# Cross attention: the prompt's values products from high and low parts of rounded operands

### What is the reference?

```python
q = rmsnorm((xn @ w_xq).reshape(bsz, t, N_HEADS_X, HEAD_DIM_X), xq_norm)
s = jnp.einsum('bqhd,bkhd->bhqk', q, mk).astype(jnp.float32) * (HEAD_DIM_X ** -0.5)
p = jax.nn.softmax(s, axis=-1).astype(mv.dtype)
o = jnp.einsum('bhqk,bkhd->bqhd', p, mv).reshape(bsz, t, N_HEADS_X * HEAD_DIM_X)
return o @ w_xo
```

### What was edited?

The transposed probabilities of prompt units (`XPT`) are written as a rounded high part by the same ScalarE copy; VectorE subtracts it from the PSUM tile into a low part (`XPTL`). Each head's memory values are split likewise once, into `XV`: high by ScalarE, low by VectorE, in units 0, 1, 6 and 11. The values product of a prompt group then has twelve float32r matmuls (two halves of the head's columns, three terms, two blocks of keys) in place of four plain ones. It waits for the low parts, and the transposes of unit u wait until the low part of unit u - 3 has been read out of their bank. Decode groups keep the plain product, through `XPTD`, the same bytes as `XPT`.

```diff
@@ -313,7 +316,10 @@
 
         XKV = [at(f"xkv{h}", [P, 4, 512], F32, o) for h, o in
                enumerate((B0 + 10 * TB, B0 + 12 * TB, B0 + 14 * TB, A0 + 8 * TB))]
-        XPT = [at(f"xpt{r}", [P, 2, 512], F32, W0 + 8192 + 4096 * r) for r in range(2)]
+        XPT = [at(f"xpt_hi{r}", [P, 2, 512], F32R, W0 + 8192 + 4096 * r) for r in range(2)]
+        XPTL = [at(f"xpt_lo{r}", [P, 2, 512], F32R, A0 + 14 * TB + 4096 * r) for r in range(2)]
+        XPTD = [at(f"xpt_dec{r}", [P, 2, 512], F32, W0 + 8192 + 4096 * r) for r in range(2)]
+        XV = [at("xv_hi", [P, 4, 512], F32R, A0 + 10 * TB), at("xv_lo", [P, 4, 512], F32R, A0 + 12 * TB)]
         XS = at("x_scores", [P, 3, 2, NMEM], F32, W0 + 16384)
 
         TH = [at(f"t{i}_hi", [P, 4, HT], F32R, B0 + 2 * i * TB) for i in range(4)]
@@ -592,6 +598,11 @@
         def xcols(u):
             p = u % 5
             return slice(256 * (p % 2), 256 * (p % 2) + 256) if p < 4 else slice(0, P)
+
+        def xlows(u):
+            return 4 * (u // 5) + u % 5
+
+        V_SPLIT = {0: 0, 1: 1, 6: 2, 11: 3}
 
         def xgroup(u):
             return 3 * (u // 5) + (u % 5) // 2, u % 5 in (1, 3, 4)
@@ -1259,7 +1270,7 @@
                 if q >= 2:
                     e.wait_ge(s.x_pv, q - 1)
                 cols = xcols(u)
-                e.activation(XPT[q % 2][:, :, cols],
+                e.activation((XPT if u % 5 < 4 else XPTD)[q % 2][:, :, cols],
                              PS[:, 3 + u % 3, :].rearrange("p (k n) -> p k n", k=2)[:, :, 0:P * xblocks(u)], ACT.Copy)\
                     .then_inc(s.x_pt, 1)
 
@@ -1280,6 +1291,11 @@
                 if u == 3:
                     act_root(e, cnt, 256)
                     cnt.bc += 2
+                if u in V_SPLIT:
+                    h = V_SPLIT[u]
+                    e.wait_ge(xkv_in[h], 64)
+                    e.wait_ge(s.tile_done, S_XO)
+                    e.activation(XV[0][:, h], XKV[h][:, 1], ACT.Copy).then_inc(s.x_vhi, 1)
                 if done is not None:
                     xo_hi(done)
                 done = q if last else None
@@ -1890,12 +1906,28 @@
                     e.tensor_tensor(B[1][:, col:col + w], PS[:, 6 + d, c:c + w], B[0][:, col:col + w].bitcast(F32),
                                     ALU.subtract).then_inc(s.x_olo, 1)
 
+            def xpt_lo(u):
+                q, _ = xgroup(u)
+                cols = xcols(u)
+                e.wait_ge(s.x_pt, u + 1)
+                e.tensor_tensor(XPTL[q % 2][:, :, cols],
+                                PS[:, 3 + u % 3, :].rearrange("p (k n) -> p k n", k=2)[:, :, 0:2 * P],
+                                XPT[q % 2][:, :, cols].bitcast(F32), ALU.subtract).then_inc(s.x_plo, 1)
+
+            def v_lo(h):
+                e.wait_ge(s.x_vhi, h + 1)
+                e.tensor_tensor(XV[1][:, h], XKV[h][:, 1], XV[0][:, h].bitcast(F32), ALU.subtract).then_inc(s.x_vlo, 1)
+
             done = None
             for u in range(N_XU):
                 if u + 3 < N_XU:
                     xmin(u + 3)
                 if u + 2 < N_XU:
                     xnorm(u + 2)
+                if u % 5 < 4:
+                    xpt_lo(u)
+                if u in V_SPLIT:
+                    v_lo(V_SPLIT[u])
                 q, last = xgroup(u)
                 if done is not None:
                     xo_lo(done)
@@ -2540,6 +2572,7 @@
                 e.wait_ge(s.x_p, u + 1)
                 if u >= 3:
                     e.wait_ge(s.x_pt, u - 2)
+                    e.wait_ge(s.x_plo, xlows(u - 2))
                 for b in range(xblocks(u)):
                     for k in range(2):
                         ins = e.transpose(PS[:, 3 + u % 3, 256 * k + b * P:256 * k + (b + 1) * P],
@@ -2557,10 +2590,21 @@
                 if q in (0, 1, 4, 6):
                     e.wait_ge(s.bc_used, cnt.used(cnt.bc))
                     e.wait_ge(s.stat_read, cnt.stat)
+                if g < 2:
+                    e.wait_ge(s.x_plo, 4 * h + 2 * g + 2)
+                    e.wait_ge(s.x_vlo, h + 1)
+                    for d in range(2):
+                        for m, (wt, xt) in enumerate(((XV[0], XPT), (XV[0], XPTL), (XV[1], XPT))):
+                            for k in range(2):
+                                v0 = k * NMEM + d * P
+                                ins = e.matmul(PS[:, 6 + d, 0:w], wt[:, h, v0:v0 + P], xt[q % 2][:, k, 0:w],
+                                               start=(m == 0 and k == 0), stop=(m == 2 and k == 1))
+                    ins.then_inc(s.x_pv, 1)
+                    return
                 for d in range(2):
                     for k in range(2):
                         v0 = k * NMEM + d * P
-                        ins = e.matmul(PS[:, 6 + d, 0:w], XKV[h][:, vv, v0:v0 + P], XPT[q % 2][:, k, 0:w],
+                        ins = e.matmul(PS[:, 6 + d, 0:w], XKV[h][:, vv, v0:v0 + P], XPTD[q % 2][:, k, 0:w],
                                        start=(k == 0), stop=(k == 1))
                 ins.then_inc(s.x_pv, 1)
 
```

More of the change, by code:

```diff
@@ L171, in __init__ @@
         self.x_pt = sem("x_pt")
+        self.x_plo = sem("x_plo")
+        self.x_vhi = sem("x_vhi")
+        self.x_vlo = sem("x_vlo")
         self.x_pv = sem("x_pv")
```

### What does the profiler show before the change?

The page is one execution under the profiler, slowest core; times in us unless marked ns, Lnnn a source line. Parts: engine busy times, 40 slices in busy tenths (PEclk is TensorE's granted clock), DMA queues, the critical chain, the costliest instruction groups (busy, mean ns, idle before and its releaser), DMA issues.

```text
span 1566.0 us, 26810 instructions
## 1 busy us (share of the span) xinstructions
PE 1535.9 (98%) x10992; PEld 1450.5 (93%) x10992; DVE 954.6 (61%) x1339; ACT 585.3 (37%) x1006; POOL 251.5 (16%) x330
## 2 busy tenths in 40 slices
PE   8999999999999999999999899999998999999999
PEld 7999999977668999996799899999998999999999
DVE  6745777756668543446444876666664578546653
ACT  5521031125666322135322633334333433333332
POOL 1011000001100100000000055555444311010110
PEclk9999999999999999999999999999999999999999
DMA  7424111102110534012312153433344866354563
GB/s 253 159 96 170 47 45 44 44 1 90 62 43 28 161 134 149 28 41 86 97 71 83 42 195 147 148 140 134 131 178 167 287 220 203 105 181 128 176 216 105
DMA packets 63038, 189.32 MB, mean 121 GB/s; under 512 B 7888, under 2 KB 12040, under 8 KB 62784
## 3 DMA queue, kind: packets, MB, share of 16 engines
q1 hardware_dynamic: 37280, 91.11, 18.0%
q0 software_dynamic: 25648, 96.65, 17.1%
HBM read 138.58 MB, written 54.12 MB: 123 GB/s over the span
## 4 chain that ended last, share of the span: by engine, by line
PE 48%; DMA 3%; DVE 2%; issue 1%; POOL 1%; ACT 1%; DVEq 0%; ACTq 0%; POOLq 0%
PE ps L2679 20%; PE ps L2700 18%; PE ps L406 6%; DMA a<-wdn 2%; PE ps L2563 2%; PE ps L2535 2%; DVE t_raw L1956 1%; DMA quads_d<-quad_sum 0%; DMA w_raw<-wdn 0%; PE ps L2545 0%; DVE t_lo L1961 0%; POOL Y L950 0%; DVE B_lo L1890 0%; DVE wq_lo L1986 0%; DVE stat_row L492 0%
## 5 line engine op out<-in xcount | busy, mean ns | idle before, releaser
L406 PE MATMUL ps<-A_hi,w_hi 128*128 128x364 f32 x768 | 174.1, 335 | 0.3 <-DVE Y L1476 0.3
L406 PE MATMUL ps<-A_hi,w_lo 128*128 128x364 f32 x768 | 169.5, 329 | 0.0
L406 PE MATMUL ps<-A_lo,w_hi 128*128 128x364 f32 x768 | 169.1, 328 | 0.0
L370 ACT ACTIVATE w_hi<-w_raw 128x1024 fp32r<-128x1024 f32 x42 | 44.2, 1058 | 297.0 <-PE ps L406 193.8
L406 PEld LDWEIGHTS ps<-A_hi,w_hi 128*128 128x128 f32 x768 | 131.1, 188 | 14.0 <-issue 13.7
L406 PEld LDWEIGHTS ps<-A_lo,w_hi 128*128 128x128 f32 x768 | 133.5, 188 | 0.0
L406 PEld LDWEIGHTS ps<-A_hi,w_lo 128*128 128x128 f32 x768 | 133.4, 188 | 0.0
L374 DVE TENSOR_TENSOR w_lo<-w_raw,w_hi 128x1024 fp32r<-128x1024 f32 x43 | 52.4, 1222 | 107.3 <-ACT w_hi L370 107.0
L2679 PE MATMUL ps<-t_hi,wq_hi 128*128 128x272 f32 x480 | 101.1, 292 | 8.4 <-DVE hid_stage L2002 4.3
L2679 PE MATMUL ps<-t_hi,wq_lo 128*128 128x272 f32 x480 | 100.7, 292 | 0.0
L2679 PE MATMUL ps<-t_lo,wq_hi 128*128 128x272 f32 x480 | 100.7, 292 | 0.0
(11 more groups left out here) (295 smaller groups left out, 3558.0 us busy)
## 6 DMA issues: line engine op xcount, KB each, us to landing
w_raw<-slabs SPq DMA_DIRECT2D x67, 512.0 KB, 3.6
quads_d<-quad_sum POOLq DMA_DIRECT2D x64, 272.0 KB, 2.9
w_raw<-wdn POOLq DMA_DIRECT2D x32, 512.0 KB, 4.0
r_raw_a<-quads_d SPq DMA_DIRECT2D x56, 272.0 KB, 3.1
r_raw_b<-quads_d SPq DMA_DIRECT2D x56, 272.0 KB, 2.8
quads_d<-hid_stage POOLq DMA_DIRECT2D x48, 272.0 KB, 2.9
Y<-xT POOLq DMA_DIRECT2D x16, 546.0 KB, 4.3
y_d<-Y POOLq DMA_DIRECT2D x16, 546.0 KB, 3.1
```

The source lines that it names most:

```text
L370: e.activation(WH[:, par], RAW[:, par], ACT.Copy).then_inc(s.w_hi, 1)
L406: ins = e.matmul(PS[:, 3 * par + c, 0:CH], wt[:, wpar, w], xt[:, col:col + CH], start=(first and n == 0 and m == 0), stop=(last and n == l ...
```

### How fast was the old version?

| | before |
|---|---|
| median of 3 runs | 1564.82 us (1564.42 to 1564.97) |
| profiled execution, its own time | 1567.81 us |
| profiled execution, its span | 1566.0 us |
| TensorE matmuls busy | 1535.9 us (98%) |
| VectorE busy | 954.6 us (61%) |
| ScalarE busy | 585.3 us (37%) |
| GpSimd busy | 251.5 us (16%) |
| values products (L2563), 96 records | first 703.3, last 773.1 us |
| scores (L2535), 144 records | first 687.9, last 756.8 us |

### Faster or slower?

Change in run time: +0.48%.

| | before | after |
|---|---|---|
| median of the timed runs | 1562.75 us (8 runs, 1562.0 to 1564.97) | 1571.74 us (8 runs, 1567.4 to 1578.14) |
| ratio after to before | | 1.0048, 95% interval 1.0033 to 1.0064 |
| profiled execution, own time and span | 1567.81, 1566.0 us | 1569.6, 1567.6 us |
| TensorE matmuls busy | 1535.9 us | 1533.0 us |
| VectorE busy | 954.6 us | 964.0 us |

A forecast was written before the change was run, and what follows sets the result against it. TensorE was taken to bound cross attention: 6.2 us won on eight values groups, less 0.7 us of stalls, leaves a gain of 5.5 us. Predicted 1559.3 us, with 1557.4 to 1563.6 us as the range for 8 in 10.

The forecast's parts named there:

- TensorE sets the pace and its products get cheaper: Cross attention, eight prompt values groups: twelve rounded matmuls take 2.72 us in place of 3.50, saving 0.78 us each, 6.2 us.
- VectorE's added work: Cross attention on VectorE: 16 subtractions of 686 ns and four for the values of some 0.61 us, 13.4 us off the path.
- ScalarE's four copies: Cross attention on ScalarE: four added copies of about 0.6 us each, for which ScalarE has room.
- VectorE's slack: VectorE between values groups: two output subtractions (1.29 us), then minimum, normalization and low part, leaving about half a microsecond.
- stalls of 0.7 us: Cross attention, eight values groups: stalls from VectorE's order take 0.7 us of the 6.2 us won, leaving 5.5 us.
- The way to the other side: Eight values groups each wait for two 0.686 us subtractions, 11 us; kernel near 1569.6 us; slower by over 0.2%: chance 0.08.

### Why was the prediction wrong?

The main cause of the slowdown is that TensorE now waits for VectorE. The values products need low parts that VectorE makes, and VectorE, which takes its work in order, comes to them late. In the profiles the waits ahead of the eight prompt groups rose from 1.1 to 9.1 us: 6.0 us of them are direct waits for a low part ahead of three groups, and 2.6 us (0.5 before) are waits of two groups for a query normalization that the new work pushes back. With all low parts left out and the twelve matmuls kept, the kernel took 1561.3 us, 4.5 us less than the kernel before on the same chip; with the low parts made but not waited for, 1.3 us less, which is not clear of no difference; with both, as changed, 7.5 us more.

- **TensorE sets the pace and its products get cheaper: right, a size was off.** The forecast was 0.78 us less for each of eight groups, 6.2 us, from the rate of 364-column matmuls (0.161 us each). Measured were 0.6 us, from about 3.47 to 2.86 us, 4.9 us in all. Matmuls of 512 columns started 0.465 us apart by twos, 0.232 us each, a little more than the 0.227 us scaled by columns, and the first two of a group take 0.54 us. The plain product's price fits what the Trainium skill's page "FP8 and Floating Point Precision", section "TensorE Precision Notes", says of it, four passes through the array: 3.44 us for four matmuls of 512 columns is 0.86 us each, four times 0.215 us, where one rounded matmul of that size took 0.232 us.
- **VectorE's added work, 13.4 us: right.** 16 low parts of 683 ns and four of 688 ns (608 ns were forecast) make 13.7 us by their durations; VectorE's busy time, in which overlapping records count once, rose by 9.4 us over the whole kernel. ScalarE's four copies, forecast at 0.6 us each, took 626 ns.
- **VectorE's slack, "about half a microsecond of slack by my count", and stalls of 0.7 us: this step failed.** In place of 0.7 us, 8.0 us of waits were added. The count took one regular round of VectorE's work: two output subtractions, a minimum, a normalization, a low part. It left out what else stands in VectorE's order in this stage: the reciprocal of the query statistics with its two mixing operations (1.85, 0.36 and 0.50 us) just ahead of the low part whose group waited 2.29 us, the query normalizations (1.47 us) that two groups need in any case and that are now pushed back (waits of 1.07 and 1.52 us), a split of output weights (1.22 us) in the round of the group that waited 2.14 us, and, new with the change, the values' low part, with its own wait for ScalarE, ahead of the first group (1.57 us). All but the last stood there before and cost 0.52 us ahead of one group, since a group needed only ScalarE's copy and VectorE caught up during the 3.5 us of its products. The room for a low part was short, too: ahead of the group that waited 2.29 us ScalarE's copy ended at 720.46 and TensorE was through with its transposes at 721.99, so a low part of 0.68 us costs nothing only if VectorE turns to it almost at once, and it came at 723.34. That VectorE had 2 us in 10 to spare was true and did not help; what counted was what stood ahead of one instruction. When the same instructions were put in another order on VectorE the kernel took 1566.19 us, 2.5 us over the kernel before in place of 7.5. So the order matters, but that order took back only 5.0 of the 12.0 us between no low parts and all of them. The Trainium skill's page "PSUM — Partial Sum Buffer", section "Engine vs sequencer instructions", calls VectorE's queue strict FIFO; in this trace the eight VectorE instructions from the reciprocal at 719.42 to the values' low part at 723.94 do start in the program's order.
- **The way to the other side** that was named, each group waiting 1.4 us for its two subtractions, 11 us in all, and an end at 1569.6 us, is near what came about, though slower had got a chance of 0.08 only. It was right in kind for three groups, which waited 1.6 to 2.3 us for a low part; two more waited for the query normalization, which it did not name, one waited 0.5 us for neither, and two did not wait. That its sum, 4.8 us more than before, lies so near the 5.0 us of the trace is luck: the waits were fewer, the products won less, and the clock cost 1.6 us.
- **The clock** was in no term. Behind the wait of 2.29 us TensorE was granted 0.50 of its clock, and one group took 4.42 us in place of 2.86: 1.6 us more.

Not settled: the trace after accounts for 5.0 us, and the timed runs say 7.5 us (5.2 to 10.0). The runs after scatter widely, and the two longest, 1574.43 and 1578.14 us, have the lowest mean granted clock, 0.990 against 0.993 to 0.995 of the others. That would fit a lower clock behind waits in more places than in the one trace, but it is argued and not shown: the kernel before, timed beside the experiments, scatters as well (1560.57 to 1568.82 us on one chip, granted clock 0.991 to 0.997), and in both profiles the clock falls outside this stage too (0.98 before and 0.97 after from 900 to 1000 us).

### What carries over to other kernels?

Where a matmul gets an operand that another engine must first make, list everything that stands ahead of that one instruction in that engine's order, occasional work too (statistics, weight splits, normalizations), and not its share of busy time. A producer that was allowed to lag behind its consumer cannot be put on the consumer's path at the price of its instruction alone. And read a named releaser against when that instruction ended: ahead of the longest wait the profile named ScalarE's copy, but the copy that the group needed had ended 3.8 us before, and with the wait for VectorE's low part left out the 2.29 us were gone.

### What was not expected of the hardware?

A single wait of TensorE can cost more than its length. In the trace after, 2.29 us of idle time were followed by a granted clock of 0.50 from 724.5 to 727.7 us, and the group behind them took 1.6 us longer than the others; in the kernel without the values' low parts, 2.44 us of idle time at the same place by 0.50 from 726 to 729 us; in the kernel with the same instructions in another order on VectorE, 1.95 us by 0.50 from 730 to 733 us. The wait of 2.14 us ahead of 763.51 in the trace after was not followed by a fall (1.00 from 760 to 770 us). The Trainium skill's page "TensorE: Matmul & The Clock Gate", section "Part 1: The HAM clock gate", says that the throttled state is the default and that activity releases it; the three falls behind idle time agree, and why the fourth wait was spared no run here shows.
